# Tanh behind the attention's copies, scanned weights sooner, a branch tile as filler, and the last down projection with tokens in rows

**Profiler page.** The page is one execution under the profiler, slowest core; times in us unless marked ns, Lnnn a source line. Parts: engine busy times, 40 slices in busy tenths (PEclk is TensorE's granted clock), DMA queues, the critical chain, the costliest instruction groups (busy, mean ns, idle before and its releaser), DMA issues.

```text
span 1593.5 us, 32163 instructions
## 1 busy us (share of the span) xinstructions
PE 1528.8 (96%) x14083; PEld 1344.9 (84%) x14083; DVE 801.8 (50%) x1492; ACT 336.4 (21%) x712; POOL 274.6 (17%) x145
## 2 busy tenths in 40 slices
PE   7999999799799899999999999999999999999998
PEld 2667768688689688998888999998999888899997
DVE  2342334655653326667531866522766753176643
ACT  1102133533432301033400121000104340012000
POOL 3404001000000035762200000003566310000000
PEclk9999999899899999999999999999999999999999
DMA  9322330000002524433334444553443323344551
GB/s 350 113 69 90 107 132 3 2 3 16 5 15 95 134 106 159 159 109 131 132 110 155 159 159 165 183 158 107 159 159 132 134 107 130 134 159 167 182 183 39
DMA packets 110907, 191.68 MB, mean 120 GB/s; under 512 B 20888, under 2 KB 27296, under 8 KB 110640
## 3 DMA queue, kind: packets, MB, share of 16 engines
q1 hardware_dynamic: 109776, 188.29, 34.4%
q0 software_dynamic: 960, 1.33, 0.3%
q10 hardware_dynamic: 32, 0.01, 0.0%
HBM read 188.57 MB, written 1.05 MB: 119 GB/s over the span
## 4 chain that ended last, share of the span: by engine, by line
PE 85%; DVE 4%; PEld 3%; ACT 2%; issue 2%; DMA 2%; DVEq 1%; ACTq 1%; SPq 0%; PEldq 0%
PE psum L1383 22%; PE psum L1242 13%; PE psum L1217 13%; PE psum L939 6%; PE psum L864 4%; PE psum L1493 3%; PE psum L1238 3%; PEld psum L1512 2%; PE psum L1428 2%; PE psum L1100 2%; PE psum L1512 2%; PE psum L1532 1%; DMA arena<-in_x 1%; PE psum L1462 1%; PE psum L1307 1%
## 5 line engine op out<-in xcount | busy, mean ns | idle before, releaser
L1383 PEld LDWEIGHTS psum<-arena 128*128 128x128 f32 x3136 | 350.5, 192 | 0.1
L1383 PE MATMUL psum<-arena 128*128 128x128 f32 x3136 | 350.5, 274 | 0.0
L1242 PEld LDWEIGHTS psum<-arena 128*128 128x128 f32 x2240 | 254.3, 192 | 8.7 <-issue 8.0
L1242 PE MATMUL psum<-arena 128*128 128x128 f32 x2240 | 260.9, 275 | 0.0
L1957 ACT ACTIVATE arena<-psum 128x512 f32<-128x512 f32 (+6 forms) x238 | 116.1, 494 | 646.4 <-PE psum L1383 176.7
L1217 PE MATMUL psum<-arena 128*128 128x256 f32 x928 | 202.6, 379 | 0.0
L1217 PEld LDWEIGHTS psum<-arena 128*128 128x128 f32 x928 | 175.3, 189 | 25.6 <-issue 0.3
L817 POOL TENSOR_TENSOR arena<-arena 128x1024 f32<-128x1024 f32 x12 | 28.2, 2353 | 565.3 <-DMA arena<-in_w_in 516.1
L939 PEld LDWEIGHTS psum<-arena 64*64 64x64 f32 x3072 | 92.3, 134 | 6.6 <-issue 4.4
L939 PE MATMUL psum<-arena 64*64 64x64 f32 x3072 | 96.1, 219 | 1.4 <-issue 1.4
L1512 PE MATMUL psum<-arena 128*128 128x256 f32 x336 | 73.4, 379 | 0.8 <-issue 0.8
(11 more groups left out here) (392 smaller groups left out, 1914.2 us busy)
## 6 DMA issues: line engine op xcount, KB each, us to landing
arena<-in_w_in SPq DMA_DIRECT2D x33, 2048.0 KB, 7.8
arena<-in_w_up SPq DMA_DIRECT2D x16, 2048.0 KB, 8.6
arena<-in_w_down SPq DMA_DIRECT2D x16, 2048.0 KB, 7.9
arena<-in_w_out SPq DMA_DIRECT2D x6, 2048.0 KB, 8.3
arena<-in_w_branch SPq DMA_DIRECT2D x6, 2048.0 KB, 7.6
arena<-in_mod_w SPq DMA_DIRECT2D x5, 2048.0 KB, 14.1
arena<-in_w_in SPq DMA_DIRECT2D x3, 1024.0 KB, 6.0
arena<-in_w_in SPq DMA_DIRECT2D x12, 256.0 KB, 4.7
```

What stands on the lines that cost most here:

```text
L1242: mm = pe.matmul(b[:, n * P:(n + 1) * P], left[:, k, n * P:(n + 1) * P], right[:, k, :], start=k == 0, stop=k == half - 1)
L1383: mm = pe.matmul(b[:, n * P:(n + 1) * P], left[:, k, n * P:(n + 1) * P], right[:, k, :], start=first and n == 0 and k == 0, stop=last and ...
```

**Old kernel.**

| what | us |
|---|---|
| median of three runs | 1595.86 |
| the profiled execution's own time | 1595.55 |
| its span in the trace | 1593.5 |
| TensorE matmuls busy | 1528.8 (96%) |
| VectorE busy | 801.8 (50%) |
| ScalarE busy | 336.4 (21%) |
| add of a 128x256 product, end of the down projection | 0.42 |
| square of 128x512 from PSUM with its sum, then the read of the sum | 0.60 and 0.19 |
| root of the sums, then reciprocal | 0.29 and 0.16 |
| two scalings of 128x512 with gain | 1.41 |
| Tanh of 128x1024 | 1.06 |
| copy of 128x768 transposed weights | 0.81 |

**Task.**

```python
def _layer(x, positions, g_mix, w_in, b_forget, w_branch, w_out, g_mlp, w_up, w_down):
    h = _rmsnorm(x, g_mix)
    proj = h @ w_in
    (qa, ka, va, qb, kb, vb, fl, qc, kc, vc, qi, ki, wi, gl) = jnp.split(proj, COL_SPLITS, axis=-1)
    ...
    br_a = _stick_breaking_attention(heads(qa, SB_HEADS), heads(ka, SB_HEADS), heads(va, SB_HEADS))
    ...
    gates = jax.nn.sigmoid(gl.reshape(b, s, N_BRANCH, D_MODEL))
    y = (gates[:, :, 0, :] * (br_a @ w_branch[0])
         + gates[:, :, 1, :] * (br_b @ w_branch[1])
         + gates[:, :, 2, :] * (br_c @ w_branch[2]))
    x = x + y @ w_out

    h2 = _rmsnorm(x, g_mlp)
    x = x + jnp.square(jax.nn.relu(h2 @ w_up)) @ w_down
    return x

def second_block(x, ...):
    for layer in range(DEPTH_2):
        x = _layer(x, ...)
    return _rmsnorm(x, g_final)
```

**Modification.** Four things change. In each even step of the attention, ScalarE's Tanh of the gates moves from ahead of the two copies to behind them. For pairs of kind A, VectorE's last gate addition of the first set moves behind the scan that makes the weights. At the last step, TensorE makes the first tile of branch A's projection between the transposes and the values. In the last layer the residual is transposed before the down projection, which then has tokens on the partitions (products of 128x256 in four matmuls, not eight of 128 columns); the first half of the result is squared and multiplied by the gain during the second half, and after the last product only the rest is squared and scaled, ScalarE scaling the first half and VectorE the second.

```diff
@@ -353,12 +353,17 @@
             p += [(f"wT{i - 1}", "A", 2)]
         if i < len(PAIRS):
             p += [(f"gl{i // 2}_{m}", "D", 1) for m in GATE_STEPS[i % 2][1]]
+        else:
+            p += [("br00", "D", 1)]
         if i:
             p += [(f"o{i - 1}", "A", 1)]
-    p += [(f"br{b}{n}", "D", 1) for b in range(3) for n in range(4)] + [(f"out{n}", "D", 1) for n in range(4)]
+    p += [(f"br{b}{n}", "D", 1) for b in range(3) for n in range(4) if b or n] + [(f"out{n}", "D", 1) for n in range(4)]
     p += [("ss2", "A", 1), ("up0", "D", 1), ("up1", "D", 1)]
     p += [(f"up{n}", "A", 1) for n in range(2, 2 * FIRST_SEVEN)]
-    p += [(f"{g}_{m}", "A" if m == 1 else "D", 1) for g in [f"up{c}" for c in range(FIRST_SEVEN, 8)] + ["dn0", "dn1"] for m in PRODUCTS]
+    p += [(f"up{c}_{m}", "A" if m == 1 else "D", 1) for c in range(FIRST_SEVEN, 8) for m in PRODUCTS]
+    if l == LAYERS - 1:
+        p += [(f"row{m}{n}", "A", 1) for m in range(2) for n in range(2)]
+    p += [(f"dn{h}_{m}", "A" if m == 1 else "D", 1) for h in range(2) for m in PRODUCTS]
     return p
 
 
...
@@ -1291,6 +1294,12 @@
                     product_of_halves(b, w, m, [head_sums[:, i % 2, y] for y in range(3)], x[0] == "v").then_inc(ly.filled, 1)
 
 
+            def branch(b_, ns):
+                w = use_chunk(pe, n0 + N_IN + b_, l).rearrange("p k n -> p (k n)").rearrange("p (k n) -> p k n", n=D)
+                ly.wait_emptied(pe, f"o{4 * 'BAC'.index('ABC'[b_]) + 3}", l)
+                for n in ns:
+                    tiles(f"br{b_}{n}", w, (2 * n * P, (2 * n + 1) * P), src=br[:, b_], ks=4)
+
             last = len(PAIRS)
             for i in range(last + 1):
                 if i < last:
@@ -1336,6 +1345,8 @@
 
                 if i < last:
                     gate_products(GATE_STEPS[i % 2][1])
+                else:
+                    branch(0, range(1))
                 if i:
                     b = take_bank(ly, f"o{i - 1}", l)
                     if i == 1:
@@ -1352,10 +1363,7 @@
                     mm.then_inc(ly.filled, 1)
 
             for b_ in range(3):
-                w = use_chunk(pe, n0 + N_IN + b_, l).rearrange("p k n -> p (k n)").rearrange("p (k n) -> p k n", n=D)
-                ly.wait_emptied(pe, f"o{4 * 'BAC'.index('ABC'[b_]) + 3}", l)
-                for n in range(4):
-                    tiles(f"br{b_}{n}", w, (2 * n * P, (2 * n + 1) * P), src=br[:, b_], ks=4)
+                branch(b_, range(0 if b_ else 1, 4))
             for h in range(2):
                 w = use_chunk(pe, n0 + N_IN + 3 + h, l)
                 for n in range(2):
...
@@ -1378,10 +1386,14 @@
                         pe.wait_ge(sem("weight_sums"), SEVENS * l + i + 1)
                     left, right = operands[m]
                     b = bank_of(m)
-                    for n in range(2):
+                    for n in range(1 if tokens_in_rows else 2):
                         for k in range(half):
-                            mm = pe.matmul(b[:, n * P:(n + 1) * P], left[:, k, n * P:(n + 1) * P], right[:, k, :],
-                                           start=first and n == 0 and k == 0, stop=last and k == half - 1, skip_group_check=True)
+                            if tokens_in_rows:
+                                mm = pe.matmul(b[:, 0:T], right[:, k, :], left[:, k, :], start=first and k == 0, stop=last and k == half - 1,
+                                               skip_group_check=True)
+                            else:
+                                mm = pe.matmul(b[:, n * P:(n + 1) * P], left[:, k, n * P:(n + 1) * P], right[:, k, :],
+                                               start=first and n == 0 and k == 0, stop=last and k == half - 1, skip_group_check=True)
                             if m == 4 and n == 0 and k == 0:
                                 mm.then_inc(sem("sums_read"), 1)
                     if last:
@@ -1397,6 +1409,13 @@
                 if c == FIRST_SEVEN:
                     pe.wait_ge(sem("token_sums"), 5 * l + 1)
                 seven(c - FIRST_SEVEN, w, ht, [tok[:, n] for n in range(4)], lambda m: take_bank(ly, f"up{c}_{m}", l), True, True)
+            if l == LAYERS - 1:
+                for m in range(2):
+                    for n in range(2):
+                        b = take_bank(ly, f"row{m}{n}", l)
+                        for k in range(4):
+                            mm = turn(b[:, k * P:(k + 1) * P], xr[:, 4 * n + k, m * P:(m + 1) * P])
+                        mm.then_inc(ly.filled, 1)
             for h in range(2):
                 for q in range(4):
                     w = use_chunk(pe, n0 + N_IN + 13 + 4 * h + q, l)
...
@@ -1404,7 +1423,7 @@
                         pe.wait_ge(sem("token_sums"), 5 * l + 2 + q)
                     x = hff[:, q * KT:(q + 1) * KT, :]
                     mm = seven(8 - FIRST_SEVEN + 4 * h + q, w, x, (hid1[:, q], hid2[:, q], token_halves(x)[1], hid4[:, q]),
-                               lambda m: bank(ly, f"dn{h}_{m}", l) if q else take_bank(ly, f"dn{h}_{m}", l), q == 0, q == 3)
+                               lambda m: bank(ly, f"dn{h}_{m}", l) if q else take_bank(ly, f"dn{h}_{m}", l), q == 0, q == 3, l == LAYERS - 1)
                     if q < 3:
                         mm.then_inc(sem("down_read"), 1)
 
...
@@ -1749,14 +1765,14 @@
                                 act.activation(pp[:, s, x, cs], zm[:, s, x, cs], ACT.Exp, bias=nmx[:, s, x, m:m + 1],
                                                accum_out=sums[:, s, x, m:m + 1])
                         done("exps_ready")
-                if i and i % 2 == 0 and i < last:
-                    gates_out(i // 2 - 1)
                 if i:
                     weights_out(i - 1)
                 if i == last:
                     gates_out(GATES - 1)
                 if i:
                     values_out(i - 1)
+                if i and i % 2 == 0 and i < last:
+                    gates_out(i // 2 - 1)
             norm_scalar(act, ly, "ss2", "squares2", l, done, emptied, lambda k: ly.wait_emptied(act, f"out{k // 2}", l))
             for n in range(2, 2 * FIRST_SEVEN):
                 ly.wait_filled(act, f"up{n}", l)
@@ -1774,8 +1790,19 @@
                     act.activation(v, v, ACT.Relu)
                     act.drain()
                     act.activation(v, v, ACT.Square).then_inc(sem("hidden_squared"), 1)
+            if l == LAYERS - 1:
+                ly.wait_filled(act, "row11", l)
+                for m in range(2):
+                    for n in range(2):
+                        emptied(ly, copy(rows[:, m, 512 * n:512 * n + 512], bank(ly, f"row{m}{n}", l)))
+                done("rows_ready")
             first_product("dn0")
             act.wait_ge(sem("mlp_added"), 4 * l + 2)
+            if l == LAYERS - 1:
+                act.activation(rsq[:, 0:1], one_, ACT.Sqrt)
+                for m in range(2):
+                    final_squares(act, 2 * m, rows[:, m, 0:512], ssq[:, 0, m:m + 1])
+                done("final_squares")
             first_product("dn1")
 
         def prepare_scalar(act, j, copy, done, emptied):
@@ -2066,17 +2093,19 @@
             if second:
                 for l in range(LAYERS):
                     layer_scalar(act, l, copy, done, emptied)
-                act.activation(rsq[:, 0:1], one_, ACT.Sqrt)
+                act.wait_ge(sem("mlp_added"), 4 * LAYERS - 1)
+                final_squares(act, 4, rows[:, 1, 512:1024], ssq[:, 1, 1:2])
+                final_squares(act, 6, rows[:, 0, 512:768], ssq[:, 1, 0:1])
+                act.wait_ge(sem("mlp_added"), 4 * LAYERS)
+                final_squares(act, 7, rows[:, 0, 768:1024], ssq[:, 2, 0:1])
+                done("final_squares")
+                act.wait_ge(sem("final_sums"), 1)
+                act.activation(rstdf, ssq[:, 0, :], ACT.Sqrt, bias=eps(NORM_EPS), scale=1.0 / D)
+                done("final_roots")
+                act.wait_ge(sem("first_half_gained"), 1)
+                act.wait_ge(sem("final_inverses"), 1)
                 for m in range(2):
-                    for n in range(2):
-                        en.wait_filled(act, f"fin{m}{n}")
-                        act.activation(sq[:, 4 * m + 2 * n:4 * m + 2 * n + 2, :].rearrange("p a t -> p (a t)"),
-                                       bank(en, f"fin{m}{n}"), ACT.Square, accum_out=ssq[:, m, n:n + 1])
-                    done("final_squares")
-                    act.wait_ge(sem("final_sums"), m + 1)
-                    act.activation(rstdf[:, m:m + 1], ssq[:, m, 0:1], ACT.Sqrt, bias=eps(NORM_EPS), scale=1.0 / D)
-                    done("final_roots")
-
+                    act.activation(rows[:, m, 0:512], rows[:, m, 0:512], ACT.Copy, scale=rstdf[:, m:m + 1]).then_inc(sem("first_half_scaled"), 1)
 
         def gained(dve, gain, ready, ks):
 
...
@@ -2677,9 +2706,11 @@
             for i in range(len(PAIRS)):
                 if PAIRS[i][0] != "A":
                     masked(i)
```

(96 more changed lines are left out.)

1 line of the change is left out of this document (removed).

**Outcome.** The edit cost 0.59% of the run time.

| kernel | median us | runs | ratio to the kernel before (95% interval) |
|---|---|---|---|
| before | 1596.14 | 5 | |
| changed | 1606.04 (1603.13 to 1607.72) | 5 | 1.0059 (1.0044 to 1.0073) |

The change makes the kernel about 10 us slower; the forecast was 1589.2 us. The profiled execution of the changed kernel took 1606.04 us, its span is 1604.2 us and its mean granted TensorE clock 0.977, against 1593.5 us and 0.985 before.

The account below looks back on a forecast made before the run. TensorE was taken to bound both the attention and the end. Savings of 4.6 us (2.3 us a layer) and 2.4 us made 7.0 us off 1595.86, a bit less for new waits: 1589.2 us, range 1586.8 to 1592.2.

Parts of the forecast that it names:

- brings the last scanned weights forward: Attention, pairs of kind A: deferring one gate addition brings these weights sooner, gaining 0.8 of a 1.46 us TensorE wait per layer.
- covers the last copy's 0.99 us: Attention, last step: 3.5 us of work due later anyway fills TensorE's whole 0.99 us wait for the copy, in each layer.
- takes away a wait of 0.52 us: Attention, even steps: moving Tanh behind the copies removes TensorE's 0.52 us wait but delays the next Sigmoid by about 0.5 us.
- The 1.21 us wait behind four exponentials stays: Attention: one of TensorE's four idle places in the first layer, 1.21 us, was expected to remain unchanged.
- The end gives 2.4 us: Last down projection and tail: 9.5 - 7.6 - 1.94 + 2.4 = 2.4 us saved, with the 16 transposes costing 1.94 us.
- The strongest way to slower: Tanh delays ten places by 0.5 us and four row banks hold TensorE some 6 us: about 1600 us; slower 0.02.

**Why the prediction was wrong.**

The forecast was 1589.2 us, 7 us less than before; measured were 1606.04 us, 0.59% (0.44% to 0.73%) more than before.

**The main cause.** The change moves VectorE's addition of a gate product behind the scan of the pair, and that addition is what frees the product's PSUM bank. In an even pair of kind A (the stick-breaking pairs, whose weights come out of scans) the plan gives the seventh product's bank next to the second product of the following pair, which TensorE comes to only one gate product later. TensorE works in order, so it stands until the whole scan chain and the addition are done: 15.1 us in four waits (1.86 and 5.71 us in each layer), where it had waited 8.3 us in all. After the waits it worked for a while at half the granted clock, which cost another 6.3 us in the profiled execution. With the additions put back ahead of the scan, and all else of the change kept, the kernel took 1586.42 us (0.9948 of the kernel before). With the deferral alone on the kernel before it took 1605.23 us (1.0076). With every engine's order of the changed kernel kept and only the banks dealt out anew, so that the two products no longer share one, it took 1590.53 us (0.9964), with 2.1 us of waits for such additions left. That last run shows that it was the bank. A first deal of the banks freed the same two products but put another one, whose addition also stands behind the scan, into a bank that is needed soon: 1596.87 us (1.0011), with 8.8 us of waits for that other addition. The Trainium skill, Perfetto Trace Analysis, section Matmuls, asks that "Independent matmul groups should rotate through different PSUM banks" so that one group's evacuation overlaps the next one's matmuls. The groups rotate here in both kernels. Before, the trace agrees: the seventh product's addition was done at 740.57 us of the span (740.15 + 0.42), and TensorE took its bank at 744.15 us without a wait. After, the rotation is the same and TensorE waits 5.71 us, so it is only worth what the order of the evacuations leaves of it.

**The step that failed: deferring the addition "brings the last scanned weights forward".** The forecast gave it 0.8 of 1.46 us a layer and no price. Both halves were wrong. The price was the held bank: the forecast never asked which product takes the bank next. And nothing came forward. The chain started 1.7 us sooner behind the sixth product's addition, and ended as late, 10.9 us behind it in both traces. GpSimd's sums of gate weights, which run beside it, set its pace: the first masking ended 0.8 us behind the end of one sum and the second 0.8 us behind the end of the next, in both traces, and the first one's 1.7 us of earlier start became 1.7 us of length (2.69 us, 0.98 us before). With the banks dealt out anew and the addition still behind the scan, TensorE waited 1.45 us a layer for the scanned weights, as before the change. Beside GpSimd's sums its maskings took 2.69 and 2.75 us and its scans 3.89 us; with three of these sums cut to a few elements, the rest left out, they took 0.96, 0.95 and 1.91 us, the wait of 5.71 us became one of 0.19 us, and the kernel fell to 1587.21 us, with the deferral still in it. So the late weights waited for GpSimd's work and not for the addition. The Trainium skill, SBUF — State Buffer, section Who interferes with whom, says that a VectorE instruction with two SBUF inputs contends with a GpSimd instruction that reads SBUF. The maskings and scans are such instructions, and the trace agrees with 2.7 against 0.95 us (0.98 us where a masking began as a sum was about to end); VectorE's additions with one operand in PSUM kept their 0.42 us throughout.

**The filler, one tile of branch A's projection between the last transposes and the values, covers the last copy's 0.99 us.** Right: that wait is gone in the changed kernel and in the one with the additions put back, and it stands at 0.99 us in both kernels without the filler that were profiled beside them.

**Tanh behind the copies takes away a wait of 0.52 us and delays Sigmoid by about 0.5 us.** The wait is gone. Sigmoid did start later, by 0.3 us against the matmuls around it, but that cost nothing, as the wait for scanned weights stayed at 1.46 us with the additions put back. It was bound by the chain on VectorE beside GpSimd's sums.

**The 1.21 us wait behind four exponentials stays.** Wrong, to the good side: with the additions put back, only 2.9 us of waits are left of 8.3. The saving there was 5.4 us, where the forecast had 4.6 us for the whole attention. The wait goes with the length of VectorE's four scalings of the first sparse pair's weights, which run beside GpSimd's sums ahead of the scores for those exponentials. Over the traces of all nine kernels, two layers each, they took 4.77 to 4.94 us in the five places with the wait (1.21 to 1.47 us) and 2.75 to 3.15 us in the 13 without it. With the new end alone one layer was of the first sort and one of the second, so it hangs on small shifts; no run moved the scalings by themselves.

**The end gives 2.4 us.** Right in kind and a little small. The traces have 3.5 us: 2.1 us in the tail (9.5 to 7.4 us; the forecast had 1.9 us) and 1.4 us in the projection with the transposes (the forecast had 0.5 us), since the projection's 448 entries (the profile has two for a float32 matmul) took 97.0 us where 97.8 us were expected, and the transposes held TensorE for 1.75 us. With the new end alone the kernel took 1588.51 us (0.9943 to 0.9979 of the kernel before).

**The strongest way to slower** was said to be Tanh, and the four banks for the transposed rows holding TensorE at the start of the last projection. Neither cost anything: the transposes and the first product behind them ran without a wait. It was a bank after all, but one that the forecast had not looked at.

Without the deferral the number would have been near, 1586.42 us measured, but for partly other reasons: the traces have 3.0 us of waits taken away by filler and Tanh as forecast, 2.4 us of the wait that was said to stay, 3.5 us at the end and not 2.4 us, and nothing of the 1.6 us that the deferral was to bring. The difference between that kernel and the changed one is 19.5 us by the spans of their profiled executions: 15.1 - 2.9 = 12.2 us of waits, 6.3 us of clock, and 1 us elsewhere.

**What to carry to other kernels.**

Before an evacuation from PSUM is moved to a later place, look up in the bank plan which group takes that bank next and where it stands in TensorE's order; the price of the move is the time from there to the new place of the evacuation, not the length of the instruction moved. When a chain is to be started sooner, ask also what runs beside it: here the maskings and scans beside GpSimd's sums ended only once a sum had ended, so an earlier start gained nothing. And a wait in a dense stream of matmuls can cost more than its length: here the clock added from nothing to nine tenths of it (no loss, or 1.62 us, behind a wait of 1.86 us).

**What the hardware did that was not expected.**

- During an idle stretch of 5.7 us on TensorE the granted clock fell from full to half, and the following 32 entries took 5.38 to 6.73 us in four cases where 3.84 us is usual. After waits of 1.86 us it was either unchanged (3.84 us) or lost too (5.46 us). After waits of 3.3 us, in the kernel with other banks, 48 entries took 7.23 us where 5.62 us is usual, and after waits of 1.45 and 1.06 us close together, in the kernel with the second deal of banks, 16 entries took 3.48 us where 1.95 us is usual, at a granted clock of 0.56. The Trainium skill, TensorE: Matmul & The Clock Gate, section A second HAM failure mode: psum-queue depth-cycling, tells of a kernel whose small idle gaps between groups that cycle through PSUM banks make the clock fall and rise; the traces here agree as far as the clock fell around such gaps at a bank hand-over.
- VectorE's instructions with both inputs in SBUF took up to 2.9 times as long beside GpSimd's sums (2.69 and 2.75 against 0.95 us; four scans 3.89 against 1.91 us). Two of the three sums took longer as well, 2.53 and 2.84 us where the same lines take 2.00 and 2.35 us.
- How long a VectorE instruction took beside a sum depended on when it started: it ended some 0.8 us behind the sum's end (the first masking, started 2.24 us behind the sixth product's addition before the change and 0.53 us behind it after, ended 3.22 us behind it both times).
- Matmuls of 128x256 cost 97.0 / 448 = 0.2165 us an entry, against 2 x 0.1118 = 0.2236 us for the two of 128 columns that they replace, 3% less for the same product.
